# A four-layer hybrid diffusion step on eight cores: the order of norms, tables, modulation columns and first loads

**Profiler page.** How to read it: one execution, slowest core, us unless ns; L and a number is a source line. 1 busy time by engine, 2 the same in 40 slices (tenths; PEclk the granted TensorE clock), 3 DMA queues, 4 the chain that set the end, 5 groups by cost and what they waited for, 6 DMA issues and landing times.

```text
span 3839.9 us, 62622 instructions; the slowest of 8 cores (3812.5 to 3839.9 us)
## 1 busy us (share of the span) xinstructions
PE 3515.5 (92%) x21076; PEld 1774.6 (46%) x21392; DVE 1981.8 (52%) x3364; ACT 1527.6 (40%) x2482; POOL 476.2 (12%) x612
## 2 busy tenths in 40 slices
PE   4979998899988899899997999899998899989995
PEld 1434554555553355455553345445554335545553
DVE  2333748444563464744463445574446346484447
ACT  1475136211465712521164841431145671352123
POOL 1000003101020000311111000131012000031003
PEclk9999999999999999999998999999999999999997
DMA  9766415655154344465328343155535444242201
GB/s 220 167 123 130 67 23 73 82 75 77 22 173 109 71 105 72 69 93 85 57 47 240 90 105 61 30 85 82 87 56 178 119 98 93 43 66 45 44 1 77
DMA packets 220338, 339.64 MB, mean 88 GB/s; under 512 B 10112, under 2 KB 184192, under 8 KB 215424
## 3 DMA queue, kind: packets, MB, share of 16 engines
q0 software_dynamic: 178560, 178.80, 33.1%
q1 hardware_dynamic: 41472, 156.81, 12.8%
HBM read 455.64 MB, written 58.72 MB: 134 GB/s over the span
## 4 chain that ended last, share of the span: by engine, by line
PE 76%; DMA 8%; DVE 6%; issue 4%; ACT 3%; POOL 1%; SPq 0%; another core or an unknown queue 0%; DVEq 0%; ACTq 0%; POOLq 0%
PE PS L499 68%; DMA X<-mtab 5%; PE PS L604 4%; PE PS L579 2%; DVE X L1197 2%; DVE X L1163 1%; DMA kT_out<-SCR 1%; DMA RG<-w_in 1%; DVE X L1200 1%; PE PS L514 1%; PE PS L666 1%; PE PS L665 1%; DMA v_out<-SCR 1%; ACT X L771 1%; DMA SCR<-w_mod 0%
## 5 line engine op out<-in xcount | busy, mean ns | idle before, releaser
L499 PE MATMUL PS<-HM,RG 128*128 128x512 bf16 (+4 forms) x6474 | 1303.7, 347 | 121.1 <-DVE SCR L1175 31.6
L499 PEld LDWEIGHTS PS<-HM,RG 128*128 128x128 bf16 x6624 | 621.1, 98 | 710.8 <-issue 205.4
L875 ACT ACTIVATE ZB<-PT 128x512 bf16<-128x512 bf16 (+2 forms) x544 | 304.0, 561 | 966.8 <-DVE PT L1208 934.5
L1163 DVE SCALAR_TENSOR_TENSOR X<-PS,DER,X 128x512 f32<-128x512 f32 (+2 forms) x680 | 449.2, 666 | 456.8 <-PE PS L499 454.1
L1208 DVE TENSOR_SCALAR PT<-PS,CST 128x512 bf16<-128x512 f32 (+2 forms) x544 | 359.9, 667 | 352.7 <-PE PS L499 347.5
L499 PE MATMUL PS<-ZB,GK 128*128 128x512 bf16 (+2 forms) x2139 | 406.0, 347 | 12.1 <-DVE X L1163 4.2
L835 ACT ACTIVATE PT<-PS 128x512 bf16<-128x512 f32 (+1 forms) x272 | 144.5, 531 | 540.4 <-PE PS L499 521.6
L499 PE MATMUL PS<-ZB,RG 128*128 128x512 bf16 (+2 forms) x1610 | 327.7, 348 | 1.5 <-issue 0.2
L499 PEld LDWEIGHTS PS<-ZB,GK 128*128 128x128 bf16 x2176 | 209.4, 98 | 199.4 <-issue 15.1
L817 ACT ACTIVATE GK<-PS 128x1024 bf16<-128x1024 f32 (+2 forms) x248 | 233.6, 967 | 81.3 <-PE PS L579 81.0
L848 ACT ACTIVATE HM<-X 128x512 bf16<-128x512 f32 (+2 forms) x272 | 150.2, 552 | 241.1 <-PE PS L499 113.4
(11 more groups left out here) (119 smaller groups left out, 3581.1 us busy)
## 6 DMA issues: line engine op xcount, KB each, us to landing
X<-mtab SPq DMA_DIRECT2D x128, 448.0 KB, 5.2
RG<-w_in POOLq DMA_DIRECT2D x72, 512.0 KB, 13.8
SCR<-w_mod POOLq DMA_DIRECT2D x54, 512.0 KB, 8.1
RG<-w POOLq DMA_DIRECT2D x48, 512.0 KB, 9.1
GK<-w POOLq DMA_DIRECT2D x48, 512.0 KB, 18.2
xs<-X SPq DMA_DIRECT2D x9, 2048.0 KB, 8.4
X<-xs SPq DMA_DIRECT2D x9, 2048.0 KB, 20.8
QB<-w POOLq DMA_DIRECT2D x32, 512.0 KB, 11.1
```

The source lines that it names most:

```text
L499: mm = e.matmul(ps(*name)[:, 0:n], lhsT=lhs(w, kc), rhs=rhs(w, kc), start=(kc == 0), stop=(kc == nk - 1))
L875: e.activation(out=HID[k % 2][:, fc, 0:TN[t]], in_=pt("w1", l, g, t, fc)[:, 0:TN[t]], func=AF.Square).then_inc(*sig("act_out", ("ff", l, g ...
L1163: e.scalar_tensor_tensor(out=xt(t)[:, oc, :], in0=ps(*name)[:, 0:TN[t]], scalar=der(kind, t, oc), in1=xt(t)[:, oc, :], op0=ALU.mult, op1=A ...
```

**Starting point.**

- time before, median of 3: 3826.63 us (3826.36 to 4090.16)
- the profiled execution's own time: 3841.43 us
- its span, slowest core (core 4): 3839.9 us (cores 3812.5 to 3839.9)
- TensorE busy, matmuls: 3515.5 us, 92%
- VectorE, ScalarE, GpSimd busy: 1981.8, 1527.6, 476.2 us
- mean granted TensorE clock, core 4: 0.976
- chain of waits: TensorE / DMA / VectorE: 76% / 8% / 6%
- on that chain: bias tables' DMA: 5%

**Computes.**

```python
mod = (jax.nn.silu(cond) @ w_mod + b_mod)[:, None, :]
sh1, sc1, g1, sh2, sc2, g2 = jnp.split(mod, 6, axis=-1)
h = x * (1 + sc1) + sh1
q, k, v, u, bg, cg, ga, gc = jnp.split(h @ w_in, SPLIT_POINTS, axis=-1)
attn = _merge_heads(attend(_heads(q), _heads(k), _heads(v))) @ w_attn_proj
conv = (bg * _short_conv(cg * u, conv_w, conv_b)) @ w_conv_proj
mix = (jax.nn.sigmoid(ga) * attn + jax.nn.sigmoid(gc) * conv) @ w_o
x = _layer_norm(ALPHA * x + g1 * mix, ln1_g, ln1_b)
h = x * (1 + sc2) + sh2
f = jnp.square(jax.nn.relu(h @ w1 + b1)) @ w2 + b2
x = _layer_norm(ALPHA * x + g2 * f, ln2_g, ln2_b)
```

**Patch.** Six orders are changed; no operation is added or taken away, except that the last layer's final scale and shift goes from GpSimd to ScalarE.

- First norm: the first tile's sums come after two groups of the second tile's output projection, not four; its first half is normalised beside that tile and its second beside the third, where both halves stood. ScalarE does a tile's modulated copies before the next tile's copies and squares.
- Second norm: the last tile's sums come in the second k/v tile of the next layer, not the first, and its three scratch slots are taken before that tile's v.
- Second pair's tables: none between the q evictions of the first pair, four between those of the third, four between the first pair's attention steps.
- Modulation: in layer 0 the next layer's columns begin at half-item 8 of the MLP, not 4.
- MLP weights and modulation columns are loaded in another order (same places in the list for three layers, earlier ones in layer 0; the first four halves of columns before the last tile's affine).
- First loads: x tiles from the second on start after v's weights, not after k's.

```diff
-MOD_AT = 4
+MOD_AT = (8, 4, 4, 4)
+LOADS_AT = ((3, 5, 11, 13), (5, 7, 13, 15), (5, 7, 13, 15), (5, 7, 13, 15))
...
 def norm_blocks(nt):
-    blocks = [("wo", n) for n in range(2, nt)] + [("w1", 0), ("w1", 1)]
+    blocks = [("wo", n) for n in range(1, nt)] + [("w1", 0), ("w1", 1)]
     for k in range(nt - 1):
         blocks += [("w2", k), ("w1", k + 2)]
-    halves = [(j, 4 * h) for j in range(nt) for h in range(2)]
-    out = {blocks[0]: halves[0:2]}
-    for b, h in zip(blocks[1:], halves[2:]):
-        out[b] = [h]
-    return out
+    return dict(zip(blocks, [(j, 4 * h) for j in range(nt) for h in range(2)]))
 def norm_chunks(nt, block, c):
-    halves = norm_blocks(nt).get(block, [])
-    if len(halves) == 2:
-        return [(halves[c // 4][0], halves[c // 4][1] + c % 4)]
-    return [(j, c0 + c) for j, c0 in halves if c < 4]
+    half = norm_blocks(nt).get(block)
+    first = 4 if block == ("wo", 1) else 0
+    return [(half[0], half[1] + c - first)] if half and first <= c < first + 4 else []
 def mod_halves(l, k):
-    j = k - MOD_AT
+    j = k - MOD_AT[l]
...
         if norm is not None:
             sums(l - 1, 2, norm)
+            scratch(l - 1, 2, norm)
         for i in range(n // 128):
             bank.rotate("v", l, t, i)
...
-        if norm is not None:
-            scratch(l - 1, 2, norm)
...
-                kv(l, t, nk, n == len(kvt) - 1, full_tiles(l - 1)[-1] if n == 0 and l else None)
+                kv(l, t, nk, n == len(kvt) - 1, full_tiles(l - 1)[-1] if n == 1 and l else None)
...
-                if norm is not None and oc == 4:
+                if norm is not None and oc == (2 if norm == 0 else 4):
                     ln_sums(l, 1, norm)
...
-                    if n < 4:
-                        load_em(l, 1, 2 * hp + n)
+                    if hp == 2 and n < 4:
+                        load_em(l, 1, n)
...
-                    if 1 <= hp < 3:
-                        at_b = b - starts[hp]
-                        if at_b % 2 == 0 and at_b < 16:
-                            load_em(l, hp + 1, at_b // 2)
+                    if hp < 3:
+                        n = (b - starts[hp]) // 2 + (4 if hp == 0 else 0)
+                        if (b - starts[hp]) % 2 == 0 and n < 8:
+                            load_em(l, hp + 1, n)
...
             for n, t in enumerate(tiles):
+                if n == 1:
+                    rstd(l, 1, tiles[0])
+                for c in range(8):
+                    norm_beside(("wo", n), c)
+                if n >= 2:
+                    rstd(l, 1, tiles[n - 1])
                 for c in range(8):
                     ybys(l, 1, t, c)
-                    norm_beside(("wo", n), c)
-                if n:
-                    rstd(l, 1, tiles[n - 1])
...
                 if g == 3:
+                    for c in range(4 if n >= 2 else 0):
+                        modulated(l, 2, tiles[n - 2], c if end else 4 + c)
                     for c in range(8):
                         ybys(l, 2, t, c)
-                        if n >= 2 and c < 4:
-                            modulated(l, 2, tiles[n - 2], c if end else 4 + c)
...
-                if n == 1:
-                    rstd(l, 2, tiles[-1])
                 for c in range(12):
+                    if n == 1 and c == 4:
+                        rstd(l, 2, tiles[-1])
...
-                    if n and c == 5:
+                    if n and c == (3 if n == 1 else 5):
                         ln_chain(l, 1, tiles[n - 1])
...
-            for k in range(-4, 0):
-                mod_half(l, k + 5)
+            for j in range(4):
+                mod_half(l, MOD_AT[l] + j)
             affine(l, 1, tiles[-1])
             for k in range(2 * len(items)):
-                if k == 2 * nt - 3:
-                    load_w1(2)
...
-                mod_half(l, k + 5)
+                if k in LOADS_AT[l]:
+                    n = LOADS_AT[l].index(k)
+                    (load_w1, load_w2)[n % 2](2 + n // 2)
+                if k >= 3:
+                    mod_half(l, MOD_AT[l] + 1 + k)
...
-                    e.wait_ge(*at("w", "k", 0, kh))
+                    e.wait_ge(*at("w", "v", 0, kh))
```

More of the change, by code:

```diff
@@ L270, in plan @@
         for n, (t, nk) in enumerate(kvt):
-            kv(l, t, nk, full_tiles(l - 1)[-1] if n == 0 and l else None)
+            kv(l, t, nk, full_tiles(l - 1)[-1] if n == 1 and l else None)
         for hp in range(4):
@@ L321, in plan @@
             for oc in range(8):
-                if n and oc == 4:
+                if n and oc == (2 if n == 1 else 4):
                     sums(l, 1, tiles[n - 1])
@@ L863, in modulated @@
             k, names = (3, ("h2", l, t)) if which == 1 else (0, ("h", l + 1, t))
+            e.wait_ge(*at("x_norm", l, which, t, c))
             if which == 2 and l + 1 == DEPTH:
+                e.activation(out=xt(t)[:, c, :], in_=xt(t)[:, c, :], func=AF.Identity, bias=cst("l2b", l * 8 + c),
+                             scale=cst("l2g", l * 8 + c)).then_inc(*sig("act_out", ("x_next", l, 2, t, c)))
                 return
-            e.wait_ge(*at("x_norm", l, which, t, c))
             e.activation(out=HM[:, c, tok(t)], in_=xt(t)[:, c, :], func=AF.Identity, bias=der(k + 1, t, c),
@@ L1317, in affine @@
                     g, b = cst("l2g", l * 8 + c), cst("l2b", l * 8 + c)
-                    after = ("h", l + 1, t, c) if l + 1 < DEPTH else ("x_norm", l, 2, t, c)
+                    after = ("h", l + 1, t, c)
                 e.wait_ge(*at(*after))
@@ L1402, in gpsimd_program @@
                     load_in(l + 1, w)
-            for t in tiles:
-                affine(l, 2, t)
+                for t in tiles:
+                    affine(l, 2, t)
     def sync_program(e):
```

**Estimate beforehand.** TensorE, busy 92% of the span, sets the time, so only its idle time counts. Terms 21 + 22 - 8 + 18 + 13 + 4 + 1 = 71 us, taken as 63 us: likeliest 3763 us, range 3733 to 3802 us.

**Outcome.** New time over old: 0.9966, so close to no change.

The changed kernel took 3814.7 us (median; 3810.8 in the profiled execution) against 3830.97 us: ratio 0.9966, 95% interval 0.9956 to 0.9975. Both medians include slow executions, in which the cores of a die ran at a lower clock; without these they are 3811.2 and 3826.4 us, and every ratio here is taken without them. By the ratio the change is about 13 us faster, not the 63 us forecast, and the time is outside the range of 3733 to 3802 us.

The account below looks back on a forecast made before the run.

Parts of the forecast that it names:

- With the sums one k/v tile later, VectorE has caught up: Sum-bank waits between layers: 9 us from each of two boundaries and 3 us from the first, 21 us.
- the output projection, 22 us: Output projection: normalising eight chunks over two tiles removes TensorE's 5.51 us wait for the second chain, four times, 22 us.
- early squares: Output projection: first tile's sums, moved to the second group, find squares unfinished; charged 2 us per layer, 8 us.
- the tables, 18 us: Between q evictions, pair 1's tables wait for DMA, 24.6 us; half move into attention, saving 18 us.
- the modulation, 13 us: Layer 0: starting the modulation later removes its 12.7 us wait for weights, counted as 13 us.
- the first loads, 4 us: First loads: perhaps 4 of 14.7 us saved, since the same bytes must land.
- the end, 1 us: End of the kernel: a gain of about 1 us.
- The way to no gain: Last tile's chain holds VectorE from third k/v tile's evictions; table waits stay; near 3815 us, or 3835 with costlier early sums.

**Why the forecast was five times too large.**

**The main cause of the measured outcome.** The gain of 0.34% (ratio 0.9966, 0.9956 to 0.9975) is about what the later modulation and the end on ScalarE give by themselves: these two alone on the kernel before gave 0.9954 (0.9938 to 0.9971). The other parts cancelled. The stages that hold the tables gained some 25 us and the first norm, spread over two tiles of the output projection with earlier sums, some 14 us. Against that the second norm's sums, put one k/v tile later, cost about 15 us (that part undone alone: 0.9927), ScalarE's new order in the output projection cost about 17 us (undone alone: 0.9922), and the MLPs took 8 us more than with the modulation and the end alone. With those two costs undone together the ratio is 0.9872 (0.9844 to 0.9901), 3776 us, 13 us above the 3763 us that had been forecast for the change as it stood.

**The step that failed first: "With the sums one k/v tile later, VectorE has caught up", 21 us.** The forecast took the wait for the sum bank out by moving the last tile's sums to the second k/v tile of the next layer. It followed the bank and VectorE's queue of chunks, and took the scratch slots for granted. VectorE had caught up, and the bank's wait did go (56.7 to 7.0 us over the span). But the chain needs three slots of a ring of six through which k and v also go out to memory, and one tile later the ring hands it a slot of the second tile's k. ScalarE evicts that chunk 5.5 us after the sums are ready, and the store lands 11.7 us after the eviction began: the chain stood on VectorE for 24.53 us, 17 us of them for this slot. Each of the two stages of k, v and q between the later layers took 104.8 to 105.3 us before and 101.7 to 101.9 us after; with the sums back in the first k/v tile 94.4 to 94.9 us; with the sums later but the chain's vectors outside the ring 95.2 to 95.9 us. The last two figures also say that the 12 to 14 us stand for the bank was worth nothing here: where it was gone, TensorE waited for the k and v evictions instead (4.2, 4.1 and 1.9 us) and the stage was no shorter. An idle time with one releaser is not a saving when the next releaser is as late.

**The second step: the output projection, 22 us less 8 us for early squares.** The forecast took 5.51 us a layer for TensorE's wait for the second chain, and charged 2 us a layer for sums that would find the squares unfinished. Both prices were right where they applied: the wait for the chain went, and with the squares first the first tile's squares cost 1.7 us in the last layer (0.37 us and three times 0.45 us). What the forecast passed over is that the diff also turns ScalarE's order round: the first tile's modulated copies, each waiting for two VectorE passes, now stand before the second tile's copies and squares. These began some 9 us after that tile's last group, and TensorE stood for them: the four stages grew by 4.5 us. With the second tile's copies and squares put first and all else as in the change they shrank against before by 13.9 us (3.1 us in the first layer, 10.8 us in the others), nearly the 14 us of the forecast.

**Undersized, as far as is known: the tables, 18 us.** With the sums put back in the first k/v tile the k/v/q stages of the last three layers were 22.0 us shorter than before, and the attention stages 4.9 us (sums over the cores' means): 27 us, or 25 us against the kernel with only the modulation and the end changed. Besides the tables these stretches hold ScalarE's order at the end of the MLP. Neither was tried by itself, so that the tables gave this is argued from the waits for q evictions, which went, and not shown. Part of it is the clock: in the second layer's attention, stretches of the kernel before and after on core 0 (length; busy TensorE, weight loads, VectorE, ScalarE, GpSimd; granted clock; DMA share; GB/s), with a piece of the first one from its start,

```profile
1172.00:1330.00 158.00, 140.87 (x1042) 51.09 (x1043) 67.52 (x116) 117.35 (x139) 4.46 (x6) 0.96 0.28 67
1176.00:1180.00 4.00, 3.29 (x10) 0.87 (x8) 0.00 (x0) 3.92 (x4) 0.00 (x0) 0.50 0.63 212
```

```profile
1168.00:1319.00 151.00, 134.27 (x1031) 50.35 (x1040) 67.77 (x115) 118.47 (x139) 4.46 (x6) 1.00 0.29 70
```

TensorE is busy 6.6 us less for the same matmuls. Before, it stood for q evictions at the stage's start (2.2 us the longest), was granted 0.50 of full speed, the lower of its two levels, just after, and 0.96 over the stretch; after the change, without these stands, it was granted 1.00.

**About right: the modulation, 13 us.** The first layer's MLP fell by 9.7 us, and by 13.2 us in the kernel with only the modulation and the end changed. The 3.5 us between them, and 3.1 us by which the other MLPs grew, come with the other parts of the change; which of them was not tried.

**Nothing: the first loads, 4 us.** The start took 153.4 us before and 151.1 us after, but 150.3 us in the kernel with only the modulation and the end changed, which kept the old order of loads. The wait for the weights of k and v fell from 14.7 to 5.9 us, and TensorE then stood about 12 us at the v evictions instead. ScalarE makes these, and its third v chunk needs the slot of the first k chunk, whose store it waited for; core 5, before and after:

```profile
82.39 0.60 ACT L736 ACTIVATE SCR<-PS 128x512 f32<-128x512 f32 x1 [12.96 <-DMA kT_out<-SCR]
```

```profile
84.76 0.60 ACT L731 ACTIVATE SCR<-PS 128x512 f32<-128x512 f32 x1 [16.50 <-DMA kT_out<-SCR]
```

The store landed no earlier than before, so weights that came earlier gained nothing: it is the same ring of six slots again.

**Undersized: the end, 1 us.** It gave 6.5 us, for a reason that the forecast did not see (below).

The way to no gain that the forecast did name, the last tile's chain holding VectorE into the evictions of the third k/v tile, with about 3815 us, is near to what happened: VectorE was held and the time was 3814.7 us. That the number fits is chance: this way named neither the slots nor ScalarE's order, and held the gain at the q evictions to be lost in it, which it was not.

**What to carry to other kernels.**

When work is moved later in an engine's order, follow all that it takes at the new place: the bank, the scratch slot, the store that must leave that slot first, and the eviction that must come before the store. Price a wait by the next one behind it, not by its own length; here a stand of 13 us for one bank was worth nothing. And read a diff of orders for each engine by itself: a reordering that frees VectorE can hold ScalarE, whose copies and squares another engine waits for.

**What the runs showed of the hardware that was not expected.**

VectorE's additions of two SBUF operands were slower while GpSimd worked on SBUF beside them. The end of the kernel before, where GpSimd makes the last scale and shift, and after, where ScalarE does (groups of instructions by line, core 0: busy us, mean ns of one, idle before):

```profile
L1320 POOL TENSOR_SCALAR X<-X,CST 128x512 f32<-128x512 f32 (+1 forms) x22 | 19.8, 901 | 20.2 <-DVE X L1200 20.2
L1200 DVE TENSOR_TENSOR X<-X,SCR 128x512 f32<-128x512 f32 (+1 forms) x22 | 18.8, 856 | 2.3
L1197 DVE TENSOR_TENSOR X<-X,SCR 128x512 f32<-128x512 f32 (+1 forms) x21 | 12.1, 577 | 0.0
```

```profile
L861 ACT ACTIVATE X<-X,CST 128x512 f32<-128x512 f32 (+1 forms) x22 | 16.0, 733 | 10.8 <-DVE X L1200 10.8
L1200 DVE TENSOR_TENSOR X<-X,SCR 128x512 f32<-128x512 f32 (+1 forms) x22 | 13.1, 595 | 2.3
L1197 DVE TENSOR_TENSOR X<-X,SCR 128x512 f32<-128x512 f32 (+1 forms) x21 | 12.3, 584 | 0.0
```

The second pass (L1200) takes 856 ns beside GpSimd and 595 ns beside ScalarE; 22 of them make 5.7 us, most of the 6.5 us by which the end is shorter. The first pass (L1197), which is already running when GpSimd starts on the chunk before, does not change; the second begins while GpSimd is at work:

```profile
3790.64 0.68 DVE L1197 TENSOR_TENSOR X<-X,SCR 128x512 f32<-128x512 f32 x1
3790.89 1.07 POOL L1320 TENSOR_SCALAR X<-X,CST 128x512 f32<-128x512 f32 x1 [0.71 <-DVE X L1200]
3791.42 1.07 DVE L1200 TENSOR_TENSOR X<-X,SCR 128x512 f32<-128x512 f32 x1
```

The Trainium skill, page SBUF — State Buffer, section "Who interferes with whom", states that a VectorE instruction with two SBUF inputs contends with a GpSimd instruction that reads SBUF, and that at these ports ScalarE never waits on anyone. For VectorE the trace agrees, 856 against 595 ns; no run here tries what it says of ScalarE.
